# Causal stage of an encoder layer: TensorE's work laid out step by step, with some gate matmuls moved into it

**Profiler page.** The page is one execution under the profiler, slowest core; times in us unless marked ns, Lnnn a source line. Parts: engine busy times, 40 slices in busy tenths (PEclk is TensorE's granted clock), DMA queues, the critical chain, the costliest instruction groups (busy, mean ns, idle before and its releaser), DMA issues.

```text
span 4048.2 us, 66818 instructions; the slowest of 8 cores (4012.6 to 4048.2 us)
## 1 busy us (share of the span) xinstructions
PE 3726.4 (92%) x23164; PEld 1925.4 (48%) x23164; DVE 1745.5 (43%) x2982; ACT 2109.9 (52%) x3200; POOL 171.1 (4%) x250
## 2 busy tenths in 40 slices
PE   7768989889998999989999899998999989999898
PEld 3434534454444545445445454454544545455553
DVE  3255433553335533454343543425434255332353
ACT  4253533634457343754448554495544964448833
POOL 0010001000010000100000000000000000000000
PEclk9989999899999999999999999999999999999999
DMA  9846998278961788227761356302463014541043
GB/s 174 146 85 122 166 186 180 63 149 171 216 153 40 184 195 207 81 74 189 214 195 37 98 176 221 136 25 84 150 204 139 17 59 168 183 157 35 25 141 120
DMA packets 106467, 543.09 MB, mean 134 GB/s; under 512 B 10784, under 2 KB 12064, under 8 KB 70048
## 3 DMA queue, kind: packets, MB, share of 16 engines
q1 hardware_dynamic: 79936, 375.00, 27.3%
q0 software_dynamic: 26208, 163.82, 24.4%
HBM read 632.33 MB, written 70.25 MB: 174 GB/s over the span
## 4 chain that ended last, share of the span: by engine, by line
PE 77%; ACT 7%; DMA 6%; DVE 5%; issue 5%; ACTq 0%; DVEq 0%; SPq 0%; POOL 0%; POOLq 0%
PE psall L742 26%; PE psall L762 14%; PE psall L866 7%; PE psall L882 4%; PE psall L910 4%; PE psall L1034 4%; PE psall L1049 3%; DMA wring<-wall 3%; PE psall L1058 2%; PE psall L723 2%; ACT ftmp L1106 2%; PE psall L798 2%; PE psall L839 2%; ACT ftmp L1108 1%; PE psall L801 1%
## 5 line engine op out<-in xcount | busy, mean ns | idle before, releaser
L742 PE MATMUL psall<-hT,wring 128*128 128x512 bf16 x5248 | 1144.2, 380 | 25.4 <-DMA wring<-scr 22.3
L742 PEld LDWEIGHTS psall<-hT,wring 128*128 128x128 bf16 x5248 | 514.5, 98 | 650.1 <-issue 37.2
L762 PE MATMUL psall<-U,wring 128*128 128x512 bf16 (+1 forms) x3344 | 634.0, 347 | 15.7 <-DMA wring<-wall 15.7
L1426 DVE TENSOR_TENSOR ftmp<-ftmp,psall 128x512 f32<-128x512 f32 x352 | 242.3, 688 | 667.9 <-ACT ftmp L1199 667.9
L762 PEld LDWEIGHTS psall<-U,wring 128*128 128x128 bf16 x3344 | 328.1, 98 | 295.4 <-issue 18.7
L1194 ACT ACTIVATE ftmp<-psall 128x512 f32<-128x512 f32 x352 | 209.9, 596 | 470.1 <-PE psall L742 439.1
L1267 ACT ACTIVATE U<-psall 128x1024 bf16<-128x1024 f32 (+3 forms) x322 | 294.2, 972 | 47.6 <-PE psall L882 31.9
L801 PE MATMUL psall<-hT,wring 128*128 128x512 bf16 x1280 | 300.9, 379 | 1.9 <-DVE bkT L1468 1.9
L1440 DVE SCALAR_TENSOR_TENSOR x_sb<-psall,x_sb 128x512 f32<-128x512 f32 (+1 forms) x152 | 92.3, 607 | 485.5 <-PE psall L762 485.5
L1146 ACT ACTIVATE U<-x_sb 128x512 bf16<-128x512 f32 x104 | 65.5, 629 | 436.4 <-DVE x_sb L1440 422.5
L910 PE MATMUL psall<-hT,wring 128*128 128x512 bf16 x768 | 233.4, 406 | 49.8 <-ACT ftmp L1292 48.6
(11 more groups left out here) (146 smaller groups left out, 4201.3 us busy)
## 6 DMA issues: line engine op xcount, KB each, us to landing
wring<-scr SPq DMA_DIRECT2D x159, 1024.0 KB, 6.4
wring<-wall POOLq DMA_DIRECT2D x91, 1024.0 KB, 12.9
wring<-scr SPq DMA_DIRECT2D x78, 704.0 KB, 4.4
wring<-scr SPq DMA_DIRECT2D x57, 768.0 KB, 4.1
wring<-wall POOLq DMA_DIRECT2D x50, 704.0 KB, 8.4
scr<-wring SPq DMA_DIRECT2D x31, 1024.0 KB, 11.6
wring<-wall POOLq DMA_DIRECT2D x39, 768.0 KB, 7.6
x_sb<-xT SPq DMA_DIRECT2D x32, 512.0 KB, 11.6
```

The source lines that it names most:

```text
L742: mm = e.matmul(ps[b][:, :], Wv(i, ((2 * (fc % 2) + part) * 8 + kc) * 128, 128), hT[:, kc, :], start=(kc == 0), stop=(kc == 7))
L762: mm = e.matmul(ps[b][:, cols], Wv(i, fc * 128, 128), hid(fc)[:, cols], start=(fc == 0), stop=(fc == NFC - 1))
L1426: e.tensor_tensor(out=sg, in0=sg, in1=bank_of(kg)[:, :], op=ALU.mult).then_inc(*release(kg))
```

**Timings so far.**

| what | value |
|---|---|
| median of 3 executions | 4047.8 us (4044.96 to 4361.48) |
| profiled execution, its own time | 4049.74 us |
| span of the slowest core in it | 4048.2 us (the 8 cores: 4012.6 to 4048.2) |
| TensorE matmuls busy | 3726.4 us, 92% |
| ScalarE busy | 2109.9 us, 52% |
| VectorE busy | 1745.5 us, 43% |
| granted TensorE clock, mean of the 8 cores | 0.971 to 0.975 |
| DMA | 543.09 MB, mean 134 GB/s |

**Reference program.**

```python
    # per layer (DEPTH = 1), D = 1024, SEQ = 4096, BATCH = 8
    x = x + 0.5 * swiglu(rmsnorm(x, ffn1_norm[l]), ffn1_wg[l], ffn1_wu[l], ffn1_wd[l])
    h = rmsnorm(x, mix_norm[l])
    aq, ak, av, bq, bk, bv, cq = jnp.split(h @ w_in[l], [...], axis=-1)
    # causal: 4 heads, each with 2 score maps, chunk-causal mask, value width 128
    aq = rope(rmsnorm(aq.reshape(b, s, 4, 2, 64), a_q_norm[l]))
    ak = rope(rmsnorm(ak.reshape(b, s, 4, 2, 64), a_k_norm[l]))
    p = softmax(mask(einsum('bqhcd,bkhcd->bhcqk', aq, ak) * 64 ** -0.5))
    o_a = rmsnorm(einsum('bhqk,bkhd->bqhd', p[:, :, 0] - lam * p[:, :, 1], av), a_sub_norm[l]) * (1 - lambda_init)
    # band: 8 heads, own chunk of 64 and the 8 before it
    o_b = chunk_band_attention(rmsnorm(bq, b_q_norm[l]), rmsnorm(bk, b_k_norm[l]), bv, b_rel_bias[l])
    # memory: 4 heads into 256 tokens
    o_c = memory_attention(rmsnorm(cq, c_q_norm[l]), mk, mv)
    gates = jax.nn.sigmoid(h @ w_gate[l] + b_gate[l]).reshape(b, s, 3, d)
    y = jnp.einsum('bsnc,ncd,bsnd->bsd', jnp.stack([o_a, o_b, o_c], axis=2), w_branch[l], gates)
    x = x + y @ w_out[l]
    x = x + 0.5 * swiglu(rmsnorm(x, ffn2_norm[l]), ffn2_wg[l], ffn2_wu[l], ffn2_wd[l])
    x = rmsnorm(x, final_norm[l])
```

**Patch.**

- The causal stage gets a plan, computed when the program is built. It keeps a budget per step (690 ns for a full step) and spends it on pieces: half a block's value matmuls (57 ns per matmul), one matmul of a job (216 ns), or the turn of a head (228 ns). Each score step is followed by the pieces that fit. The values of one block can now be split over two steps.
- Jobs are the band's four value chunks and, in tiles 3 to 7, also the first 2, 4, 6, 8 and 8 gate chunks. All of them and the turns of the first three heads use bank 3. VectorE copies a finished gate chunk to SBUF as bf16.
- The chunks made beside band and memory attention go from 12 to 12, 10, 9, 8 and 8 in tiles 3 to 7, and those of the gates' stage from 12 to 10, 10, 9, 8 and 8. In tiles 0 to 2 both stay at 12.
- The tanh of a gate chunk from the causal stage is done in the gates' stage from its bf16 copy, ahead of the tanh of the chunks made there. A tanh buffer of this stage, one of six, is free once the branch product six places before it is done. VectorE's add of one is folded into the product for these chunks.
- Gate results lie in other tiles of SBUF, y in other rows of U, and the weight units of gates and branches are loaded in the order in which they are used.

```diff
@@ -421,48 +421,84 @@
         k = n % BRING
         return etmp[:, 2 * k:2 * k + 2, :] if k < 3 else U[:, 2 * k + 14:2 * k + 16, :]
 
-    def a_weighted(t):
+    BESIDE_A = (0, 0, 0, 2, 4, 6, 8, 8)
+    EARLY = (12, 12, 12, 14, 14, 15, 16, 16)
...
+
...
-            if done % nkb == 0 and done > 0 and n - done < 4:
-                plan.append(now)
-                continue
-            if n - done >= 2:
-                now.append(done)
+        steps, jobs = 4 * nkb, 8 * (4 + BESIDE_A[t])
+        plan, ends, done, piece, carry, turned, closed = [], [], 0, 0, 0, 0, 0
+        for n in range(steps):
+            now, last = [], n == steps - 1
+            part = (4 - max(n % nkb - 4 * t, 0)) / 4
+            carry = min(carry + 690 * part - 130 * (n % nkb >= 4 * t), 750) if t > 0 else 860
+            while piece < 2 * steps:
+                m = piece // 2
+                opens = m % nkb == 0 and m > 0 and piece % 2 == 0
+                if not last and (n - m < 2 or (opens and n < closed + (2 if t else 3)) or (carry <= 0 and n - m < 5)):
+                    break
+                now.append(("v", m, piece % 2))
+                closed = n
+                carry -= 57 * (4 - max(m % nkb - 4 * t, 0))
+                piece += 1
+            due = turned < 3 and n >= (turned + 1) * nkb + min(11, nkb - 1)
+            quota = min(jobs, jobs * (n + 1) // (steps - 2) + (4 if now else 12))
...
+                if not (last or (due and (turned + 2) * nkb - 1 == n) or (carry >= room and (done < quota or due))):
+                    break
+                now.append(("job",))
+                carry -= 216
                 done += 1
-                if n - done >= 2 and done % nkb and n % 2 == 0:
-                    now.append(done)
-                    done += 1
+                if done % 8 == 0:
+                    ends.append((n, "job", done // 8 - 1))
+                    if not last:
+                        break
+            if due and done % 8 == 0:
+                now.append(("turn", turned))
+                ends.append((n, "turn", turned))
+                turned += 1
+                carry -= 228
+            while last and done < jobs:
+                now.append(("job",))
+                done += 1
+                if done % 8 == 0:
+                    ends.append((n, "job", done // 8 - 1))
             plan.append(now)
-        plan[-1] += range(done, 4 * nkb)
-        return plan
+        assert done == jobs and piece == 2 * steps and turned == 3
+        return plan, ends
 
     cosb = cos_sb[:, :].bitcast(BF16).rearrange("p (a c) -> p a c", a=2)
     sinb = sin_sb[:, :].bitcast(BF16).rearrange("p (a c) -> p a c", a=2)
 
-    def gate_out(c):
-
-        if c < 4:
-            return U[:, c, :]
+    def gate_out(t, c):
+
+        if c < 3:
+            return gkeep[:, c, :]
+        if c < 5:
+            return cosb[:, c - 3, :]
         if c < 7:
-            return gkeep[:, c - 4, :]
-        if c < 9:
-            return cosb[:, c - 7, :]
-        if c < 11:
-            return sinb[:, c - 9, :]
-        return sqh[:, 1, :]
-
-    def gate_tanh(c):
-        if c < EARLY:
+            return sinb[:, c - 5, :]
+        if c < 8:
+            return sqh[:, 1, :]
+        return U[:, c - 8, :]
+
+    def on_time(t):
+
+        return list(range(BESIDE_A[t])) + list(range(EARLY[t], 24))
+
+    def gate_tanh(t, c):
+        if BESIDE_A[t] <= c < EARLY[t]:
             return ftmp[:, 3 + c % 2, :]
-        k = (c - EARLY) % 6
+        k = on_time(t).index(c) % 6
         return ftmp[:, 2 + k, :] if k < 3 else etf[:, k - 3, :]
 
-    EARLY = 12
-    LATE = (2, 1, 2, 1, 2, 2, 2, 0)
+    LATE = {12: (2, 1, 2, 1, 2, 2, 2, 0), 14: (2, 1, 1, 1, 2, 1, 2, 0), 15: (2, 1, 1, 1, 1, 1, 2, 0),
+            16: (2, 1, 1, 1, 1, 1, 1, 0)}
 
     def early_plan(t):
...
@@ -474,9 +510,12 @@
             plan[s] = 5
         plan[BLAG - 1:BLAG + 2] = [2, 5, 2]
         rest = [s for s in range(nb) if s not in turns]
-        for k in range(23):
-            plan[rest[k * len(rest) // 23]] += 1
-        return plan + [3, 3, 3] + [6, 8, 8, 8, 6, 4]
+        few = EARLY[t] - BESIDE_A[t] < 12
+        behind = ([2, 2, 2] + [4, 6, 6, 6, 4, 4]) if few else ([3, 3, 3] + [6, 8, 8, 8, 6, 4])
+        left = 8 * (EARLY[t] - BESIDE_A[t]) - sum(plan) - sum(behind)
+        for k in range(left):
+            plan[rest[k * len(rest) // left]] += 1
+        return plan + behind
 
     def early_ends(t):
...
@@ -542,6 +583,19 @@
     per_tile += GATE_UNITS
     per_tile += ["wo0", "wo1"]
     per_tile += [f"ffn2_up{i}" for i in range(11)] + [f"ffn2_dn{dc}" for dc in range(8)]
+
+    def gate_order(t):
+        units, c = [f"gate{k}" for k in range((EARLY[t] + 2) // 3)], EARLY[t]
+        for dc in range(8):
+            for _ in range(LATE[EARLY[t]][dc]):
+                if c % 3 == 0:
+                    units.append(f"gate{c // 3}")
+                c += 1
+            if dc % 2 == 0:
+                units.append(f"br{dc // 2}")
+        assert c == 24
+        return units
+
     UIDX = {nm: k for k, (nm, w) in enumerate(UNITS)}
...
@@ -576,11 +633,6 @@
     sig, dsig, at = V.sig, V.dsig, V.at
     vacant, beside, filled, full, release, released = V.vacant, V.beside, V.filled, V.full, V.release, V.released
     NORM_GAIN = (PV_FFN1, PV_MIX, PV_FFN2, PV_FIN)
-
-    def bv_plan(t, j):
-
-        over = min(9, 4 * t + 3)
-        return 8 * (j + 1) // over - 8 * j // over if j < over else 0
 
     def b_blocks(t):
...
@@ -843,16 +897,18 @@
                         unit_end[i] = key
                     yield
 
-        def attention_a(t, tails, nb, side):
-            beside_scores = banded_values(t)
+        def attention_a(t, tails, nb, side, fill):
+            values = banded_values(t)
+            plan, _ = a_plan(t)
+            jobs = 0
             nkb = 4 * t + 4
             order = [(h, j) for h in range(4) for j in range(nkb)]
...
@@ -860,15 +916,14 @@
                     q.wait_ge(*released(("pj", t, JOB["av", j - 4 * t])))
                 E = a_exp(n)
                 q.wait_ge(*released(("aS", t, h, j)))
-                for comp in range(2):
-                    for qb in range(qb0, 4):
-                        g = 4 * comp + qb
-                        mm = e.matmul(ps[g // 3][:, (g % 3) * 129:(g % 3) * 129 + 129], E[:, comp, qb * 128:qb * 128 + 128],
-                                      avc[:, j, h, 0:129], start=(j == 0 and g % 3 == 0), stop=(j == nkb - 1),
-                                      skip_group_check=True)
-                mm.then_inc(*sig("apv", t, h, j))
-
-            plan = a_weighted(t)
+                for qb in range(qb0, 4):
+                    g = 4 * comp + qb
+                    mm = e.matmul(ps[g // 3][:, (g % 3) * 129:(g % 3) * 129 + 129], E[:, comp, qb * 128:qb * 128 + 128],
+                                  avc[:, j, h, 0:129], start=(j == 0 and g % 3 == 0), stop=(j == nkb - 1),
+                                  skip_group_check=True)
+                if comp == 1:
+                    mm.then_inc(*sig("apv", t, h, j))
+
             for n, (h, j) in enumerate(order):
                 q.wait_ge(*at("rope", t, JOB["aq", h]))
                 q.wait_ge(*at("rope", t, JOB["ak", h]))
@@ -886,26 +941,28 @@
...
-                tick(tails)
-                if j == nkb - 1:
-                    while tails:
-                        tick(tails)
-                    g = a_tail(t, h, Rotation((3,)) if h < 3 else side)
-                    next(g)
-                    tails.append(g)
+                for kind, *what in plan[n]:
+                    if kind == "v":
+                        weighted(*what)
+                    elif kind == "turn":
+                        turn_head(t, *what, 3)
+                    else:
+                        next(values if jobs < 32 else fill)
+                        jobs += 1
+            g = last_turn(t, side)
+            next(g)
+            tails.append(g)
+
+        open_gate = {}
 
         def early_gates(t, side):
-
-            for c in range(EARLY):
+            for c in range(EARLY[t]):
                 dc, n = divmod(c, 3)
                 if n == 0:
-                    i = unit(f"gate{dc}")
+                    i = open_gate[t] = unit(f"gate{dc}")
                 key = ("pg", t, dc, n)
-                q.wait_ge(*vacant(key, b := side.keep()))
+                b = 3 if c < BESIDE_A[t] else side.keep()
+                q.wait_ge(*vacant(key, b))
                 for kc in range(8):
                     mm = e.matmul(ps[b][:, :], Wv(i, (n * 8 + kc) * 128, 128), hT[:, kc, :],
...
@@ -1036,7 +1091,7 @@
                     mm.then_inc(*filled(key))
                     unit_end[i] = key
                     c += 1
-                if dc in (2, 4, 6):
+                if dc % 2 == 0:
                     ib = unit(f"br{dc // 2}")
                 for n in range(3):
...
@@ -1280,17 +1335,29 @@
                 tails.append(g)
 
         def gate(t, c):
```

(159 more changed lines are left out.)

**Effect.** New time over old: 1.0128, so slower.

The kernel after the change takes 4102.47 us (median of 4 executions, 4100.24 to 4298.54) against 4049.5 us before; the ratio is 1.0128, with a 95% interval of 1.0114 to 1.0143. That is 53 us more where 34 us less were forecast.

The account below looks back on a forecast made before the run. ScalarE was taken to bound the causal stage, TensorE gates and branches, both band and memory attention. Savings of 18 + 11 + 5 = 34 us gave likeliest 4014 us, range 3983 to 4043 us.

Parts of the forecast that it names:

- ScalarE as the limit of the causal stage: Tile 7's causal stretch: ScalarE sets the 125.4 us, idle before its exponentials for only 7.6 + 0.9 us.
- 13.8 us of moved matmuls in tile 7: Causal stage of tile 7: the moved gate chunks add 13.8 us of matmuls, expected to fit in beside ScalarE.
- the handovers of bank 3: Causal stages: jobs waiting for VectorE's copies of bank 3 give back some of the finer plan's gain.
- net gain of 5 us: Over all tiles: finer plan shortens ScalarE's 8.5 us of gaps a tile, less bank 3 waits; net 5 us saved.
- the way to the other side: Causal stages: bank 3 waits starve ScalarE 3 us a head, 60 us, about 4070 us; slower by over 2%: 0.02.
- A chunk costs 1.73 us of TensorE in the gates' stage: Gates' stage: a gate chunk costs 1.73 us on TensorE; 28 moved chunks give at most 48 us.
- 18 were forecast: Gates' stage: 15 chunks leave, 26 us, less about 8 us for deferred tanh and held banks: 18 us saved.
- 11 were: Band and memory attention: 13 chunks leave, 22 us, half counted because ScalarE, VectorE and fixed order also bound it.

**Why the prediction was wrong.**

The prediction said 4014 us, with 3983 to 4043 us as the range; the kernel took 4102.47 us, 53 us more than before. It gave 0.92 to a change within 2%, which came true by size alone: the sign was the other one.

**The main cause.** The moved chunks lengthened the causal stages by more than they saved elsewhere. In tiles 3 to 7 the causal stages took 565.1 us against 482.4 us before; with the new plan but no chunk moved they took 476.4, and the kernel 4045.34 us, as before. The 88.7 us that come with the 28 chunks have two parts of similar size. One is the handover of PSUM bank 3, in which TensorE waits until VectorE has copied one result out before the next can be made there: with most of these waits taken apart the causal stages fell by 39 us and the kernel to 4064.3 us. The other is the matmuls' own time, about 42 us as an estimate: where the waits were taken apart, 20 chunks of 8 matmuls still cost 30.1 us, 0.19 us a matmul, and there are 224 of them. That alone is more than the 36 us saved elsewhere. The remaining 8 us fit the waits that were left in tile 6.

**The step that failed first: ScalarE as the limit of the causal stage, with room beside it for 13.8 us of moved matmuls in tile 7.** In the kernel before, ScalarE's idle was small, 8.5 of 125.4 us, and from that I concluded that TensorE had room. It had none. With the exponential halved in the kernel before, ScalarE sat idle 0.28 us in nearly every full step, and a step of scores and eight value matmuls still took 0.88 us. ScalarE's full exponentials start 0.90 us apart where they wait for nothing, so both engines were at their limit at nearly the same pace, 0.02 us apart. With one more matmul of 512 columns the step takes 1.10 us: 80 steps of each core did so before the change and 249 after it. With seven of the eight matmuls of every moved chunk left out, most of those steps came back to about 0.90 us and the kernel to 4081.72 us. The profile had said so: TensorE was busy 123.07 of 125.40 us in that stretch. I put it down to modelled ends of matmuls, and did not test it on the distance from one score pair to the next, 0.91 us without and 1.10 us with such a matmul in the trace of the kernel before.

**Why the plan itself erred in the same way.** It gives a step 690 ns behind its scores and counts 57 ns for a value matmul and 216 ns for a matmul of a chunk, 672 ns together. In the trace these nine take 0.78 us. The eight value matmuls take 0.46 us when the other matmul follows, as counted, and that one takes 0.32 us to the next score pair where it takes 1.73 / 8 = 0.22 us in the gates' stage; with no such matmul in between, the value matmuls take 0.56 us to the next pair (median). The score pair itself takes 0.32 us, though its two matmuls run side by side. So about 0.10 us is lost on either side of every pair of 64-row scores, and the plan has it on neither. The Trainium skill says, in TensorEngine Tiling (Array Packing), Key Properties, that changing the tiling mode drains TensorE; by that rule, the trace agrees, as the loss stands where 64-row and 128-row matmuls meet and not between value matmuls. No run here has taken the change of mode away, so this cause is read and not tested.

**The step that failed second: the handovers of bank 3.** I counted them as a small loss inside a net gain of 5 us, and named the large version as the way to the other side, with ScalarE starving 3 us at each head, 60 us over five tiles. The mechanism was that one, and it was likelier than I made it. It did not strike evenly: ScalarE stood idle 6.5 to 6.7 us at three places in tiles 3 and 5, where a chunk ends in a head's second step, 1.5 us at twelve turns of a head's output, and 0.8 to 1.9 us at some seventh or eighth steps. Taking the three long ones away saved 18 us (4084.54 us), taking most of the others away too another 20 us (4064.3 us). I should have read from the diff where a chunk's end meets the operations with which VectorE finishes the head before, as these stand in program order ahead of the copy. In the kernel before, the value chunk of each head ended by the ninth step, behind those operations, and past the first head of a tile ScalarE never waited longer than 0.53 us. The Trainium skill's Perfetto Trace Analysis, section on matmuls under Optimizing Tensor Performance, advises independent matmul groups to rotate through different PSUM banks, so that a copy overlaps the next group; the trace shows what it costs here that all these chunks share one bank, 5.5 to 5.7 us of TensorE at the three longest waits. No run here has given them a second bank.

**The steps that held.** A chunk costs 1.73 us of TensorE in the gates' stage, before and after. The gates' stages of tiles 3 to 7 and the output projections behind them gave 29.8 - 6.8 = 23 us where 18 were forecast, and band and memory 13.0 us where 11 were. These 36 us against 29 are the part of the sum that was right; they were paid for twice over in the causal stages. The finer plan alone, forecast at 5 us saved with the bank's waits counted in, saved 6.0 us in the causal stages of tiles 3 to 7 (482.4 to 476.4) and made no measurable difference to the whole kernel (4045.34 us, ratio 0.9996 with 0.9962 to 1.0031).

What stays open: the cause of the 0.10 us on either side of a score pair, why the output projections took 6.8 us longer, and some 3 us of the 53 that no stage accounts for.

**What to carry to other kernels.**

An engine that hardly waits is not proof that its partner has room: two engines in a loop can both be full. Measure the partner's room as the distance between the starts of its repeated instructions, with and without one more of the pieces that are to be moved, before moving any; here 0.91 us without and 1.10 us with one more matmul both stood in the trace of the kernel before. And where work that is to fill gaps shares one PSUM bank, list for each end of a piece which engine must empty the bank and what that engine has in its program order just then.

**What the runs showed of the hardware.**

ScalarE's exponentials of 128x1024 are reported with 1.02 to 1.20 us each while, where none waits, they start every 0.90 us. So their durations overlap and their sum overstates the engine's time; the distance of starts is the pace. A pair of 64-row scores of 512 columns holds TensorE for 0.32 us when 128-row matmuls follow, with 0.23 us of idle in the weight loads, although its two matmuls run side by side. A 128-row matmul of 512 columns takes 0.32 us when such a pair follows it and 0.22 us among its like.
